# Delta rule: two queues for the diagonal blocks, SyncE for the inverses' ways, and fixed places for the hops

**Trace summary.** The page is one execution under the profiler, slowest core; times in us unless marked ns, Lnnn a source line. Parts: engine busy times, 40 slices in busy tenths (PEclk is TensorE's granted clock), DMA queues, the critical chain, the costliest instruction groups (busy, mean ns, idle before and its releaser), DMA issues.

```text
span 2540.8 us, 29555 instructions
## 1 busy us (share of the span) xinstructions
PE 2411.9 (95%) x11620; PEld 1997.9 (79%) x11620; DVE 1310.3 (52%) x1721; ACT 799.5 (31%) x1344; POOL 259.7 (10%) x182
## 2 busy tenths in 40 slices
PE   7989899998999999999999899999999999999986
PEld 5778787877877778888877778888888888887765
DVE  4555656563545647643374674433333344433746
ACT  4222323232334436442243342122122222222341
POOL 3010101010100101001130330000000000011304
PEclk9999999999999999999999999999999999999997
DMA  6522323244343433453312223232323332322212
GB/s 170 94 65 59 72 58 70 62 67 63 94 106 83 92 73 114 139 182 100 100 58 67 83 75 108 93 97 83 105 93 99 99 99 91 108 91 83 75 57 76
DMA packets 237228, 228.75 MB, mean 90 GB/s; under 512 B 22352, under 2 KB 230736, under 8 KB 237136
## 3 DMA queue, kind: packets, MB, share of 16 engines
q1 hardware_dynamic: 227328, 225.64, 32.5%
q10 hardware_dynamic: 9808, 1.84, 0.3%
HBM read 222.47 MB, written 4.98 MB: 90 GB/s over the span
## 4 chain that ended last, share of the span: by engine, by line
PE 77%; DVE 9%; issue 6%; ACT 3%; DMA 2%; SPq 2%; POOL 0%; ACTq 0%; DVEq 0%; POOLq 0%
PE acc L840 21%; PE acc L841 20%; PE acc L842 20%; PE acc L1136 2%; PE acc L1137 2%; PE acc L1141 2%; DVE weights_lo L1226 1%; DVE work L1712 1%; PE m L917 1%; SPq L351 1%; DMA work<-diagonal_blocks 1%; PE m L987 1%; PE m L1167 1%; PE m L953 1%; PE m L925 1%
## 5 line engine op out<-in xcount | busy, mean ns | idle before, releaser
L840 PE MATMUL acc<-input_hi,weights_hi 128*128 128x512 f32 (+1 forms) x2848 | 1127.8, 396 | 46.2 <-DVE weights_lo L1226 37.8
L842 PE MATMUL acc<-input_hi,weights_lo 128*128 128x512 f32 (+1 forms) x2848 | 1103.8, 388 | 0.0
L841 PE MATMUL acc<-input_lo,weights_hi 128*128 128x512 f32 (+1 forms) x2848 | 1103.4, 387 | 0.0
L1226 DVE TENSOR_TENSOR weights_lo<-weights_raw,weights_hi 128x1024 fp32r<-128x1024 f32 x400 | 547.7, 1383 | 344.3 <-ACT weights_hi L425 342.6
L840 PEld LDWEIGHTS acc<-input_hi,weights_hi 128*128 128x128 f32 x2848 | 541.3, 190 | 169.4 <-DVE weights_lo L1226 43.6
L842 PEld LDWEIGHTS acc<-input_hi,weights_lo 128*128 128x128 f32 x2848 | 540.2, 190 | 109.2
L425 ACT ACTIVATE weights_hi<-weights_raw 128x1024 fp32r<-128x1024 f32 x400 | 417.7, 1057 | 657.2 <-PE acc L842 536.2
L841 PEld LDWEIGHTS acc<-input_lo,weights_hi 128*128 128x128 f32 x2848 | 541.2, 190 | 103.2 <-issue 1.9
L1943 POOL TENSOR_TENSOR work<-work 128x512 f32<-128x512 f32 x56 | 72.3, 1292 | 428.3 <-ACT work L714 424.2
L1881 POOL TENSOR_TENSOR small<-small 128x4 f32<-128x4 f32 (+1 forms) x20 | 25.5, 1274 | 878.6 <-DVE small L1454 384.4
L1649 DVE COPY work<-acc 128x512 f32<-128x512 f32 x64 | 41.6, 686 | 133.8 <-PE acc L842 120.7
(11 more groups left out here) (256 smaller groups left out, 2037.9 us busy)
## 6 DMA issues: line engine op xcount, KB each, us to landing
weights_raw<-in_ab_w_in SPq DMA_DIRECT2D x128, 512.0 KB, 5.1
weights_raw<-in_c_w_in SPq DMA_DIRECT2D x128, 512.0 KB, 3.8
weights_raw<-in_m_w_kv SPq DMA_DIRECT2D x32, 512.0 KB, 3.4
weights_raw<-in_ab_w_out SPq DMA_DIRECT2D x32, 512.0 KB, 4.9
weights_raw<-in_m_w_q SPq DMA_DIRECT2D x32, 512.0 KB, 3.3
weights_raw<-in_c_w_out SPq DMA_DIRECT2D x32, 512.0 KB, 4.0
residual<-in_x SPq DMA_DIRECT2D x32, 256.0 KB, 5.3
weights_raw<-in_m_w_o SPq DMA_DIRECT2D x16, 512.0 KB, 3.4
```

Of the source, the lines that this page charges most:

```text
L840: pe.matmul(out, w_hi[:, o:o + P], hi(kt), start=kt == 0, stop=False)
L841: pe.matmul(out, w_hi[:, o:o + P], lo(kt), start=False, stop=False)
L842: last = pe.matmul(out, w_lo[:, o:o + P], hi(kt), start=False, stop=kt == last_kt)
L1226: TTO(w_lo[:, s * CW:(s + 1) * CW], raw[:, c * CW:(c + 1) * CW], w_hi[:, s * CW:(s + 1) * CW].bitcast(F32), ALU.subtract).then_inc(lo_read ...
```

**Starting point.**

| what | us |
|---|---|
| median of 3 runs (2539.89 to 2545.18) | 2542.4 |
| the profiled execution's own time | 2542.59 |
| its span | 2540.8 |
| TensorE busy, whole span | 2411.9 (95%) |
| VectorE busy, ScalarE busy, GpSimd busy | 1310.3, 799.5, 259.7 |
| TensorE busy in 265 to 400 us (135 us) | 126.28 |
| TensorE busy in 400 to 535 us (135 us) | 126.59 |
| TensorE busy in 535 to 665 us (130 us) | 117.31 |
| mean granted TensorE clock in these stretches | 0.97, 0.97, 0.96 |
| one projection matmul on the chain of waits | 0.23 |

**Computes.**

```python
def gated_delta_rule(q, k, v, g, beta):
...
    n_mat = jnp.where(strict, jnp.einsum('bhnid,bhnjd->bhnij', k_beta, k) * gamma, 0.0)
    eye = jnp.eye(CHUNK, dtype=f32)
    rhs = jnp.concatenate([v * beta[..., None], k_beta * jnp.exp(decay)[..., None]], axis=-1)
    sol = lax.linalg.triangular_solve(eye + n_mat, rhs, left_side=True, lower=True, unit_diagonal=True)
    u, w = sol[..., :dv], sol[..., dv:]
...
    def step(state, xs):
        qk_i, qd_i, kd_i, u_i, w_i, cd_i = xs
        v_new = u_i - jnp.einsum('bhcd,bhde->bhce', w_i, state)
        o = jnp.einsum('bhcd,bhde->bhce', qd_i, state) + jnp.einsum('bhij,bhje->bhie', qk_i, v_new)
        state = state * cd_i[..., None, None] + jnp.einsum('bhcd,bhce->bhde', kd_i, v_new)
        return state, o
```

**Modification.** SyncE sends blocks 0, 2, 4 and 6, ScalarE sends 1, 3, 5 and 7 at hop qb. SyncE waits for all eight and reads them back; before the load of chunk 11 it sends the inverses out and reads them back. The hops e0, e3 and e4 are gone. Slots are no longer spread by weights but by fixed steps: tr moves from slot 4 to 1, dk from 9 to 6, qb from 14 to 12, e1 from 19 to 15, e2 from 22 to 18, e5 from 28 to 26, p4 from 29 to 28, y4 from 31 to 29, p5 from 33 to 32, y5 from 34 to 33, uw from 36 to 35; from r0 (38 to 37) each hop of the scan is up to one slot earlier, r7 stays at 55, s7 moves from 57 to 56, ft stays at 61.

```diff
-D_HOPS = (["tr", "dk", "qb", "e0", "e1", "e2", "e3", "e4", "e5"] + [f"{x}{s}" for s in (4, 5) for x in ("p", "y")]
+D_HOPS = (["tr", "dk", "qb", "e1", "e2", "e5"] + [f"{x}{s}" for s in (4, 5) for x in ("p", "y")]
           + ["uw"] + [f"{x}{c}" for c in range(T // CH) for x in ("r", "s")] + ["ft"])
...
+def placed(names, first, places):
+
+    at_ = [first]
+    for n in names[:-1]:
+        at_.append(at_[-1] + places.get(n, places.get(n[0])))
+    assert at_[-1] < 64, at_
+    return at_
...
-D_REPLY = {"tr": 7.0, "dk": 8.0, "qb": 4.5, "e0": 2.5, "e1": 3.3, "e2": 3.5, "e3": 2.7, "e4": 3.2, "e5": 1.5, "p": 1.7, "y": 3.0, "uw": 3.0,
-           "r": 1.5, "s": 1.9, "s7": 5.5}
+D_PLACES = {"tr": 5, "dk": 6, "qb": 3, "e1": 3, "e2": 8, "e5": 2, "p": 1, "y4": 3, "y5": 2, "uw": 2,
+            "r": 1, "s0": 2, "s2": 2, "s4": 2, "s6": 2, "s": 1, "s7": 5}
-D_SLOTS, B_SLOTS = weighted(D_HOPS, 4, 61, D_REPLY), weighted(B_HOPS, 18, 63, B_REPLY)
+D_SLOTS, B_SLOTS = placed(D_HOPS, 1, D_PLACES), weighted(B_HOPS, 18, 63, B_REPLY)
...
-                    if 1 <= like <= 4 and j == 2:
-                        sp.wait_ge(*GV("nt", like - 1 + n))
-                        for b in range(8):
-                            sp.dma_start(spilled(b), diagonal(n_t, b)).then_inc(blocks_out, 16)
-                    load_pair(dram["ab_w_in"], col + sec, C_AB + 16 * like + 4 * j, n)
+                    for c in range(4):
+                        if 1 <= like <= 4 and (j, c) == (2, 0):
+                            blocks_to_rows(like - 1 + n)
+                        if 1 <= like <= 4 and (j, c) == (2, 3):
+                            inverses_back(like - 1 + n)
+                        load(dram["ab_w_in"], col + sec, C_AB + 16 * like + 4 * j + c, 4 * c, n)
+
+            def blocks_to_rows(i):
+
+                sp.wait_ge(*GV("nt", i))
+                for b in range(0, 8, 2):
+                    sp.dma_start(spilled(b), diagonal(n_t, b)).then_inc(blocks_out, 16)
+                sp.wait_ge(blocks_out, 128 * i + 128)
+                sp.dma_start(blk_n, dram["blocks"][:, :]).then_inc(blocks_in, 16)
+
+            def inverses_back(i):
+
+                sp.wait_ge(*GV("solved", i))
+                sp.dma_start(dram["inverses"].rearrange("r (q c) -> q r c", c=BASE),
+                             prod[0:64, 0:512].rearrange("q (r c) -> q r c", c=BASE)).then_inc(inverse_out, 16)
+                sp.wait_ge(inverse_out, 16 * i + 16)
+                for w in range(2):
+                    sp.dma_start(blk_back[:, w * P:(w + 1) * P], solved(w)).then_inc(inverse_in, 16)
...
                 elif name == "qb":
+                    act.wait_ge(*GV("nt", i))
+                    for b in range(1, 8, 2):
+                        act.dma_start(spilled(b), diagonal(n_t, b)).then_inc(blocks_out, 16)
                     act.wait_ge(*GM("qb", i))
...
-                elif name == "e0":
-                    act.wait_ge(blocks_out, 128 * i + 128)
-                    act.dma_start(blk_n, dram["blocks"][:, :]).then_inc(blocks_in, 16)
-                elif name == "e3":
-                    act.wait_ge(*GV("solved", i))
-                    act.dma_start(dram["inverses"].rearrange("r (q c) -> q r c", c=BASE),
-                                  prod[0:64, 0:512].rearrange("q (r c) -> q r c", c=BASE)).then_inc(inverse_out, 16)
-                elif name == "e4":
-                    act.wait_ge(inverse_out, 16 * i + 16)
-                    for w in range(2):
-                        act.dma_start(blk_back[:, w * P:(w + 1) * P], solved(w)).then_inc(inverse_in, 16)
```

**Outcome.** Slower: a run takes 0.56% more time than it did.

| | before | after |
|---|---|---|
| median of 4 runs, us (lowest to highest) | 2543.53 (2539.89 to 2545.18) | 2559.86 (2556.32 to 2560.77) |
| ratio, 95% interval | | 1.0056 (1.0041 to 1.0071) |
| span of the profiled execution | 2540.8 | 2557.2 |

The change makes the kernel slower by 0.56%, about 14 us by the ratio and 16 by the medians. By the starts of VectorE's 400 `weights_lo` splits the changed kernel's profile is 1.7 us ahead when the delta rounds begin and 11.7 us behind when they end: 13.4 us arise in the four rounds. Another 6 us of the two profiles' difference arise in five small steps of 0.5 to 1.7 us between 840 and 1490 us, in code that the change doesn't touch.

The account below looks back on a forecast made before the run. TensorE's walk of 64 slots a delta round was taken to bound the kernel; p4 starting at 54.5 us, one slot earlier, gave 2 us a round, some 8 in all: 2535 us, 8 times in 10 between 2522 and 2549.

Parts of the forecast that it names:

- 1 to 2 us at chunks 5 and 6: Delta rounds: hop e1 at slot 15 holds VectorE until the blocks are back, costing another 1 to 2 us there.
- the start of p4 at 54.5 us: Delta rounds: p4 starts about 54.5 us into a round at slot 28, against 58.5 before; 2 us a round gained.
- The step on dk: Hop dk, moved ahead of VectorE's split of chunk 3, makes TensorE wait 5 to 7 us for it ahead of qb.
- the two returning transfers keep their 7.5 us: Third delta round: the inverses' ways out and back take 7.5 us, unchanged from the kernel before.
- p4's wait of "about 1 us": Delta rounds, hop p4: TensorE waits about 1 us for the block inverses, not 4.8.
- the credit of 3.8 us a round: Delta rounds: the shorter wait at p4, about 1 us instead of 4.8, set against the cost of dk's new place.
- one slot earlier: Delta rounds: p4 stands at slot 28 instead of 29, part of the 2 us a round gained.
- The earlier ask for the blocks: Delta rounds: two queues send the blocks and SyncE asks back as soon as they land; about 5 us fall away.
- The strongest opposite case: Late splits of chunks 3, 5 and 6 cost 8 us or more a round for p4's 4.8; time 2551 us.

**Why the prediction was wrong.**

The forecast was a gain of some 8 us, 2 us in each delta round; the measured kernel is slower, ratio 1.0056 (1.0041 to 1.0071), 2559.86 us, outside the range of 2522 to 2549.

**The main cause** is the new slots, not the new transfers. (A round has 64 slots, and a hop is a piece of the delta rule that every engine does at the hop's slot: tr, dk and qb make the triangular matrix, e1 and e2 are VectorE's inversion of its diagonal blocks, e5 spreads the inverses, and p4 is TensorE's first product with them.) With the changed transfers at the old slots the kernel took 2521.92 us (0.9898); with the new slots and the old transfers it took 2560.67 (1.0061). The early slots of tr, dk and qb cost 0.57% (putting those three alone back gave 0.9999), the slots from e1 on another 1.0% (from 0.9999 to 0.9898), of which e1 and e2 alone early made 0.32% (0.993) and the hops from e5 on alone early 0.52% (0.995). The intervals of the times do not clear the 0.32%; in the profiles it is 10.3 us of the four rounds.

**The total did not follow from its own terms.** The waits of TensorE that the forecast named for the new kernel were 5 to 7 us for the split of chunk 3, 1 to 2 us at chunks 5 and 6 and 1 us at p4: 7 to 10 us a round, against 1.6 and 4.8, together 6.4, before. That is a loss of 0.6 to 3.6 us a round, and not the gain of 2 that the start of p4 at 54.5 us stood for. Against it stood 2.5 us a round that the forecast left out (TensorE's wait for `weights_lo` in the kernel before, 10.1 us in four rounds, gone from that place after the change), which brings the middle near zero. Measured, all of TensorE's waits grew from 37.9 to 46.4 us in four rounds, 2.1 a round.

**The step on dk was right.** I forecast that dk, moved ahead of the split of chunk 3, would keep TensorE waiting 5 to 7 us a round for it, and that SyncE's block transfers would stand behind the same split. TensorE waited 24.9 us in four rounds, 6.2 a round, and the blocks left SyncE at 426.68, 5.8 us after nt. What I left out is that the wait does not end with itself: in the third round TensorE had been idle for 6.3 of the 29.0 us from tr to qb, and for 5.85 us afterwards the granted clock was 0.52, that is its lower level of 1.2 GHz for nearly the whole of them: projection matmuls took 0.43 us each instead of 0.23. From tr to qb the clock was 0.94, a mixture of its levels of 2.4 and 1.2 GHz, against 1.00 before. By the Trainium skill, "TensorE: Matmul & The Clock Gate", section "What's actually happening", the chip sets this clock by how busy TensorE has been of late; the fall right behind the wait agrees. So a gap costs more than its length. The split was also not all that dk had overtaken: with the split of chunk 3 alone moved back ahead of dk the kernel took 2551.49 us (1.003), and TensorE stood for 22.7 us at qb, in four rounds, for a gate of the V heads that VectorE also does behind dk. The 1 to 2 us that I had put at chunks 5 and 6 did not come: all four waits for `weights_lo` are those of chunk 3. They came (6.0 us in four rounds) where only e1 and e2 were early. In the third round at the old slots the longest gap was 2.4 us, the clock stayed at 1.00, and the round took 125.5 us.

**The step that failed first: "the two returning transfers keep their 7.5 us".** These are the inverses' ways out to DRAM and back. They took 11 us, from 445.8 to 456.8 in the third round. With e1 and e2 early, VectorE finishes the inversion before it splits the next chunk (6); the weight load that stands ahead of the inverses on SyncE and waits for this split then goes out at 447.06, just ahead of the inverses, which need 6.25 us to land instead of 3.36. With only e1 and e2 early the landing had a median of 6.2 us, with the old slots 3.3. Having the inverses on ScalarE's queue did not help: 3.5 us out, but 6.8 back instead of 2.3, behind the next load; 2558.68 us (1.0052). This is in line with the Trainium skill, "DMA: Bandwidth & Descriptors", section "Queues, rings and completion order": each DMA engine takes one ring's descriptors in order and goes round between rings by packets. Behind a load on the same queue, or beside one on another, the small transfer pays either way.

**The step that failed next: p4's wait of "about 1 us".** It was 3.75 us a round (15.0 in four), as the inverses came back late; I had set p4 at 54.5 us from the round's start and it began at 60.1 (458.1, counted from one slot before tr at 399.4). Of these 5.6 us the inverses' ways are 3.5, and about 2 more lie in the inversion itself: the first operation of e1, now right behind qb, took 2.11 us instead of 0.15 while GpSimd was at work (below), and it stands on the chain to p4. So the credit of 3.8 us a round that was to pay for dk's place was 1.05 us.

**A cost that I did not count: the later hops.** I read p4's place "one slot earlier" as time won, and put nothing down for the scan. With only the hops from e5 on early, TensorE waited 16.2 us at p4 instead of 11.1 and 6.5 in the scan instead of 2.1, and the ratio was 0.995 (2533.28 us) instead of 0.9898 (2521.92). A hop that depends on VectorE does not run sooner because TensorE asks sooner; TensorE gives up the projection work that would have covered the wait.

**What was right about the transfers.** The earlier ask for the blocks was expected to be worth 5 us a round, and at the old slots it is: qb to p4 took 25.7 us instead of 31.4, and VectorE no longer stood at e1 for the blocks, where it had stood for 18.4 us in four rounds. At the new slots it was worth nothing (1.0061 with the old transfers, 1.0056 with the new): in the third round qb's matmuls ended at 433.0 and VectorE came to e1 only at 434.66, when the blocks were there. Four of the eight transfers on ScalarE's queue bring nothing: with all eight on SyncE the kernel took 2552.73 us (1.0041, 1.0027 to 1.0055), no slower than the change (1.0041 to 1.0071).

**The strongest opposite case** that I named had the right mechanism in part, a late split that costs more than p4's shorter wait gives, and was too mild: 2551 us. Its 8 us or more a round for chunks 3, 5 and 6 were 6.2 us for chunk 3 alone. It left out the low clock behind the waits, the late inverses and the scan.

What stays open: some 6 us by which the profiles drift apart after the delta rounds, in small steps. The eight other kernels, compared in the same way, drift by 1.8 to 6.2 us there too, all in the same direction against the one profile of before, so part of it may belong to that profile. And putting the V gate's whole work ahead of dk, together with the split, was not tried.

**What to carry to other kernels.**

Where several engines walk one list of places, moving a hop earlier moves it ahead of other work on every engine in that order: list what it overtakes (here a weight split, a V gate, and a load that waits for the split) and when the big engine needs each. Where another engine takes 7 us to answer, the slots between question and use are filled with the big engine's own work; coming sooner for the answer only turns cover into waiting (p4's wait 16.2 us instead of 11.1). A small transfer on the critical path should be issued when no large load has just gone out, on whichever queue (6.2 us to land instead of 3.3 here).

**What the runs showed of the hardware.**

One thing I had not expected. A 64 x 8 VectorE operation, the first of e1, 0.15 us at the old slots, took 2.11 us in the changed kernel when it began while GpSimd's 128 x 1024 product ran, and two convolution taps took 3.48 instead of 1.65 us beside one:

```profile
420.94 2.78 POOL L1923 TENSOR_TENSOR work<-work,constants 128x1024 f32<-128x1024 f32 x1 [14.25 <-DVE work L1374]
434.33 2.40 POOL L1923 TENSOR_TENSOR work<-work,constants 128x1024 f32<-128x1024 f32 x1 [10.62 <-DVE work L1377]
```

```profile
434.66 2.11 DVE L1382 TENSOR_SCALAR work<-work 64x8 f32<-64x8 f32 x1
```

and at the old slots:

```profile
418.33 0.15 DVE L1383 TENSOR_SCALAR work<-work 64x8 f32<-64x8 f32 x1
```

The small operation ends at 436.77, just as GpSimd's does (434.33 + 2.40 = 436.73), as if it had been held until GpSimd was through. The Trainium skill, "SBUF — State Buffer", section "SBUF: two separate sides", says of the port pair that the two engines share that it is locked for a whole instruction and that the other engine blocks; it names as VectorE's operations that take it those in a two-port mode and, against a GpSimd operation that reads SBUF, those with two inputs in SBUF. The times of the taps, which read two inputs, and of the small operation agree; in which mode the small one ran, no row shows.

Of the schedule the runs showed that a change of slots alone, with the same instructions, moved the kernel by 38 us (2521.92 to 2559.86), more than the 23 us of the transfers that the slots were to serve.
